# A decoder block on eight cores: three buffers for split weights in place of four, and two more slots for raw weights

**Trace summary.** How to read it: one execution, slowest core, us unless ns; L and a number is a source line. 1 busy time by engine, 2 the same in 40 slices (tenths; PEclk the granted TensorE clock), 3 DMA queues, 4 the chain that set the end, 5 groups by cost and what they waited for, 6 DMA issues and landing times.

```text
span 841.2 us, 9431 instructions; the slowest of 8 cores (836.4 to 841.2 us)
## 1 busy us (share of the span) xinstructions
PE 749.1 (89%) x3281; PEld 480.5 (57%) x3281; DVE 644.6 (77%) x770; ACT 515.2 (61%) x602; POOL 0.2 (0%) x4
## 2 busy tenths in 40 slices
PE   4999999999999998899979999988898887877776
PEld 2677658877777785455545555554455554434333
DVE  4867455955646569788979999988888888877775
ACT  5735545234453347767768788766667766767664
POOL 0000000000000000000000000000000000000000
PEclk9999999999999999989999999999998999999998
DMA  8965542332227847789999999999999999999994
GB/s 256 305 168 200 169 145 73 105 110 88 76 70 234 296 151 233 243 265 325 331 324 332 318 335 335 324 333 325 336 326 335 321 333 323 331 324 325 330 326 139
DMA packets 59913, 214.90 MB, mean 255 GB/s; under 512 B 6942, under 2 KB 7070, under 8 KB 59800
## 3 DMA queue, kind: packets, MB, share of 16 engines
q1 hardware_dynamic: 57968, 210.92, 77.1%
q10 hardware_dynamic: 1898, 3.38, 1.8%
HBM read 213.14 MB, written 1.13 MB: 255 GB/s over the span
## 4 chain that ended last, share of the span: by engine, by line
PE 46%; DMA 31%; DVE 11%; ACT 6%; issue 4%; SPq 2%; ACTq 0%; DVEq 0%
DMA raw<-w_all 24%; PE ps L423 13%; PE ps L425 12%; PE ps L424 12%; DMA work<-w_all 7%; DVE wlo L995 6%; ACT whi L726 3%; SPq L398 2%; PE ps L511 2%; PE ps L444 2%; PE ps L446 1%; PE ps L562 1%; PE ps L597 1%; PE ps L616 1%; DMA work<-xT 1%
## 5 line engine op out<-in xcount | busy, mean ns | idle before, releaser
L995 DVE TENSOR_TENSOR wlo<-raw,whi 128x1024 fp32r<-128x1024 f32 x205 | 247.1, 1221 | 116.9 <-ACT whi L726 115.0
L726 ACT ACTIVATE whi<-raw 128x1024 fp32r<-128x1024 f32 x205 | 215.6, 1057 | 179.1 <-PE ps L425 135.6
L995 DVE TENSOR_TENSOR wlo<-work,whi 128x1024 fp32r<-128x1024 f32 x189 | 223.7, 1220 | 38.5 <-ACT whi L726 37.0
L726 ACT ACTIVATE whi<-work 128x1024 fp32r<-128x1024 f32 x189 | 193.3, 1054 | 65.4 <-PE ps L425 37.5
L444 PE MATMUL ps<-wlo,apair 128*64 128x512 f32 x176 | 75.9, 435 | 33.4 <-DVE wlo L995 32.0
L423 PE MATMUL ps<-whi,hhi 128*128 128x512 f32 (+3 forms) x256 | 102.3, 400 | 2.9 <-DVE wlo L995 2.9
L423 PE MATMUL ps<-whi,h2hi 128*66 128x512 f32 x176 | 73.6, 418 | 29.9 <-DVE wlo L995 24.6
L425 PE MATMUL ps<-whi,hlo 128*128 128x512 f32 (+3 forms) x256 | 99.3, 388 | 0.0
L424 PE MATMUL ps<-wlo,hhi 128*128 128x512 f32 (+3 forms) x256 | 99.0, 387 | 0.0
L423 PE MATMUL ps<-hhi,whi 128*128 128x512 f32 x176 | 72.1, 410 | 13.1 <-DVE wlo L995 12.9
L444 PE MATMUL ps<-wlo,h2pair 128*64 128x512 f32 x176 | 72.6, 424 | 0.6 <-DVE wlo L995 0.5
(11 more groups left out here) (214 smaller groups left out, 809.6 us busy)
## 6 DMA issues: line engine op xcount, KB each, us to landing
raw<-w_all SPq DMA_DIRECT2D x205, 512.0 KB, 14.9
work<-w_all SPq DMA_DIRECT2D x189, 512.0 KB, 18.2
work<-xT SPq DMA_DIRECT2D x8, 512.0 KB, 13.3
work<-bias_rows ACTq DMA_DIRECT2D x16, 66.0 KB
bias_rows<-work ACTq DMA_DIRECT2D x1, 595.0 KB
x<-x_own ACTq DMA_DIRECT2D x1, 528.0 KB
cm<-cmats ACTq DMA_DIRECT2D x1, 384.0 KB, 9.3
out<-res ACTq DMA_DIRECT2D x3, 128.0 KB, 6.7
```

The costliest lines, as they stand in the source:

```text
L726: A(whi[:, n % NW, :], raw_slot(n), ACT.Copy).then_inc(hi_ready, 1)
L995: V.tensor_tensor(wlo[:, n % NW, :], raw_slot(n), whi[:, n % NW, :].bitcast(F32), ALU.subtract).then_inc(lo_ready, 1)
```

**Timings so far.**

| | us |
|---|---|
| time before, median of 3 | 837.22 (837.08 to 837.35) |
| the profiled execution's own time | 843.0 |
| its span on the slowest core (the eight: 836.4 to 841.2) | 841.2 |
| busy: TensorE matmuls | 749.1 (89%) |
| busy: VectorE | 644.6 (77%) |
| busy: ScalarE | 515.2 (61%) |
| moved by DMA | 214.90 MB, mean 255 GB/s |

**Computes.**

```python
h = rmsnorm(x, norm_mix[l])
proj = h @ w_in[l]
...
x = x + jnp.concatenate([y_ssd, y_att, y_sc], axis=-1) @ w_out[l]
h2 = rmsnorm(x, norm_ffn[l])
g = causal_dwconv(h2 @ ffn_w_gate[l], ffn_conv_w[l])
x = x + (jax.nn.silu(g) * (h2 @ ffn_w_up[l])) @ ffn_w_down[l]
```

**Patch.** One buffer of `whi` and one of `wlo` (each 128 x 1024) are given up, and their memory holds two more raw slots: 9, and 18 with the late ones. ScalarE and VectorE run two units ahead of TensorE in their own order of work, in place of three: `side(n - 2)` follows unit `n`. The late slots begin with unit 60 in place of 59. At the start, unit 3 is split inside the loop, behind the squares of x, in place of ahead of them.

```diff
-NRAW, NW = 7, 4
+NRAW, NW = 9, 3
 MORE = 9
-N_MORE = 59
-AHEAD = 3
+N_MORE = 60
+AHEAD = 2
...
             split_x(KT // 2 - 1)
-            high(AHEAD)
             square_x(KT // 2 - 2)
             square_x(KT // 2 - 1)
-            for n in range(AHEAD + 1, NU + AHEAD):
+            for n in range(HEAD, NU + AHEAD):
                 if n < NU:
                     high(n)
                 side(n - AHEAD)
...
             rest_x(KT // 2 - 1)
-            low(AHEAD)
             add_squares(KT // 2 - 2)
             add_squares(KT // 2 - 1)
-            for n in range(AHEAD + 1, NU + AHEAD):
+            for n in range(HEAD, NU + AHEAD):
                 if n < NU:
                     low(n)
                 side(n - AHEAD)
```

**Outcome.** New time over old: 1.0274, so slower.

The change makes the kernel slower: 861.26 us (median of 4, 858.25 to 862.25) against 837.29 us (median of 4, 837.08 to 838.51). The ratio is 1.0274, 95% interval 1.0257 to 1.0292: some 23 to 24 us are lost. The bytes moved (214.90 MB) and the number of matmuls (3281) are as before.

A forecast was written before the change was run, and what follows sets the result against it. Bound by the weight stream from about 380 us: 3.2 us gained by slots, 1.6 us given back by the shorter lead (gain 1.6 to 3.2 us), against 1 to 2 us of new starving; 836.3 us, range 833.6 to 841.0 us.

The forecast's parts named there:

- What bounds the kernel: From about 380 us to the end: the weight stream; the end follows from units requested when it becomes full.
- The worth of the slots: Late slots, 18 raw slots for 16: loads go out two units earlier, 3.2 us off the end.
- After 400 us a slower split only eats into the queue of loads: After 400 us, to the end: slower splitting only uses up queued loads; no time was charged for it.
- I allow 1 to 2 us of new starving: In 310 to 385 us: three buffers hide almost no side work, so TensorE starves 1 to 2 us more.
- The argument for the other side: In 310 to 385 us: ScalarE's 19 waits each starve TensorE 0.4 us, 7.6 us, giving 841.6 us; slower had chance 0.27.

**Why the prediction was wrong.**

The prediction gave 836.3 us, faster by the worth of two more raw slots; the kernel took 861.26 us. The main cause is that TensorE has one split unit less in hand, both in the order of work and in the ring of buffers. In sequence: with the order changed to two units ahead alone, the kernel took 845.93 us (+8.9 us); with three buffers in that order, 862.64 us (+16.7 us); with the two slots, 861.26 us (-1.4 us).

**What bounds the kernel: right at first, then no longer.** The prediction held that from 380 us on the weight stream sets the end, and that the end follows from when the stream becomes full. That is so for the kernel before, and for the kernel with the order alone changed, whose 8.9 us arise early and are never given back.

**The worth of the slots: right in sign.** Forecast were 3.2 us for the slots themselves. With them in place the kernel with three buffers took 1.4 us less in the order of two units ahead, and 2.7 us less in the order of three; these differences are about as large as the intervals.

**"After 400 us a slower split only eats into the queue of loads": this step failed.** A gate and an up group are 16 units, which the stream delivers in 16 x 512 KB / 333 GB/s = 25.2 us. What TensorE takes for such a pair is read from the starts of the same matmul in neighbouring pairs, nine pairs on each of the eight cores. In each pair VectorE's convolution work leaves TensorE dry for a moment, and in some the matmuls behind that start 0.43 us apart in place of 0.23 us, the mark of the lower clock:

| | dry | pair without slow matmuls | pair with slow matmuls |
|---|---|---|---|
| kernel before, first four pairs (later ones wait for loads) | some 1.5 us | 22.8 us | none |
| order of two ahead, four buffers | 2.6 us | 23.9 us | 25.4 us (6 of 72 pairs) |
| the change: that order, three buffers | 2.6 us | 25.2 us | 26.8 us (54 of 72 pairs) |

(Medians.) So the order costs a pair 1.1 us, the lost buffer 1.3 us more, and the lower clock 1.6 us more. The order alone keeps the pair shorter than the stream's 25.2 us, and there the step of the prediction holds. The buffer brings it level with the stream, and the lower clock, which with three buffers follows three dry spells of four, makes it 26.4 us on average. The queue of loads ran short (landing after 7 us in place of 18.6), and the DMA share of 450 to 750 us fell from 1.00 to 0.95. Over eleven pairs 1.2 us make 13 us. With four buffers up to gate and three only from there, the kernel took about 853 us, some 7 us more than with four throughout: there the queue was full at first and hid part. Its unit 180 landed at 495.7 us (495.4 us with four throughout), its unit 300 at 692.1 us (684.8 us; medians of the cores).

The buffer's share is seen behind the dry spell. VectorE's convolution work for the group takes some 4 us, and in the order of two ahead TensorE runs dry for 2.6 us with three buffers and with four. But then ScalarE's next copies start, with four buffers in the order of two ahead (start, us):

```profile
491.09 1.99 ACT L726 ACTIVATE whi<-raw 128x1024 fp32r<-128x1024 f32 x2
492.98 1.05 ACT L726 ACTIVATE whi<-work 128x1024 fp32r<-128x1024 f32 x1
494.60 1.06 ACT L726 ACTIVATE whi<-work 128x1024 fp32r<-128x1024 f32 x1 [0.57 <-PE ps L425]
```

and with three, in the change:

```profile
505.39 1.99 ACT L726 ACTIVATE whi<-work 128x1024 fp32r<-128x1024 f32 x2
509.43 1.06 ACT L726 ACTIVATE whi<-work 128x1024 fp32r<-128x1024 f32 x1 [2.06 <-PE ps L425]
511.98 1.06 ACT L726 ACTIVATE whi<-work 128x1024 fp32r<-128x1024 f32 x1 [1.49 <-PE ps L425]
```

With four, a third copy follows at once, and splitting goes on while TensorE restarts. With three, it waits 2.06 us for TensorE to free a buffer, and TensorE, at half clock by then (granted 0.50 in 509 to 511 us), takes another 2.55 us until it frees the next. Two engines that had to catch up wait for each other.

**"I allow 1 to 2 us of new starving" before 380 us: mis-sized, and looked for in one place.** The prediction weighed only 310 to 385 us, where the starving rose by 4.5 us (8.2 less 3.7). The same 524 matmuls, which end with the first of gate, took 119.1 us in the change and 113.3 to 115.0 us on the cores of the kernel before: 4 to 6 us more. With four buffers in the order of two ahead they took 112.3 us, so the lost buffer costs 6.8 us here. Two other places cost 8.9 us, and the prediction had no term for them: the start, where unit 3 is split behind the last squares of x, and 161 us, where 14 us of VectorE's side work now stand ahead of a split and TensorE ran dry for 3.37 us. With these two splits alone moved back in front, the kernel with the order of two ahead took 836.95 us, no longer slower (ratio 1.0005, 0.9994 to 1.0017). Long units (24 matmuls, 5.5 us) did not make the stretch at 161 us safe, because its side work is long too.

**Waits were priced at their length only.** No term stood for the clock, though after the 3.37 us at 161 us TensorE ran at 0.50 for the next 4 us, and in gate and up the lower clock behind a dry spell cost 1.6 us a time.

**The argument for the other side had the right sign.** It said that with three buffers almost nothing is left to hide side work, and priced 19 waits of one stretch at 7.6 us, 841.6 us in all. For that stretch this is near the measured 4 to 6 us. What it left out is gate and up, and the two places where the order costs.

**What to carry to other kernels.**

A ring between engines that work in a fixed order has to cover the longest piece of side work that stands between two of its fills, not the mean; look through the whole program for that piece. A full queue ahead of a stage hides a slow stage only while the stage's period, its stalls and the slower matmuls behind them included, stays below the queue's: compare the two per group (26.4 against 25.2 us here). And order and ring belong together: here three buffers with three units ahead took 940.92 us, with two ahead 862.64 us, since with three ahead ScalarE waited for TensorE, and so held up side work that TensorE needed, at nearly every unit (31 of 35 between 90 and 340 us).

**What was not expected of the hardware.**

The same dry spell can leave the clock or not. With the order of two ahead and four buffers, eight of the slowest core's ten spells of 2.6 us in gate and up were followed by matmuls 0.23 to 0.29 us apart, as here (TensorE; start, us):

```profile
492.90 0.45 PE L423 MATMUL ps<-whi,h2hi 128*66 128x512 f32 x1 [2.60 <-DVE wlo L994]
493.19 0.40 PE L424 MATMUL ps<-wlo,h2hi 128*66 128x512 f32 x1
```

In the change, eight of ten spells of 2.57 to 2.74 us were followed by a few matmuls at that pace and then some 0.43 us apart:

```profile
507.32 0.46 PE L423 MATMUL ps<-whi,h2hi 128*66 128x512 f32 x1 [2.74 <-DVE wlo L994]
...
508.70 0.63 PE L425 MATMUL ps<-whi,h2lo 128*66 128x512 f32 x1
509.13 0.63 PE L423 MATMUL ps<-whi,h2hi 128*66 128x512 f32 x1
```

On all eight cores it was 11 of 80 spells with four buffers and 56 of 80 in the change. What tells the two apart was not settled. A low granted clock alone does not mean lost time either: in 450 to 750 us it is 0.95 in the kernel before, where the stream sets the pace, and 0.94 in the change. In gate and up the lower clock costs 1.6 us wherever it follows; how much of the loss ahead of gate it makes stays open.
